# A two-layer encoder trunk with experts on one core: four of the 19 places for expert weights move into the mixer's weight buffers

## The diff under test

Four ring places (8 to 11) are put into the mixer's `raw`, which now lives as long as the kernel; the buffer outside the mixer keeps seven. SyncE fills them in the mixer, two after each half of `w_out` has been split, and the router then loads 12 to 18, so no piece waits for the gather. The row scale is no longer multiplied into the gathered rows: gate takes it as the scale of its silu, up in the product with the gate. Gathered rows have two buffers, which TensorE transposes directly. The table of hits is written in two halves. The loop over layers is written out in Python, so all names get the layer's number.

```diff
@@ mixer_block
-        raw = sb("raw", [2, KT, 512])
+        raw = T["raw"]
@@ mixer_block, sync
             for half in range(2):
+                sp.wait_ge(sem["lo_split"], KT * (N_IN + 1 + half))
+                for n in range(IN_ARENA + IN_RAW * half, IN_ARENA + IN_RAW * (half + 1)):
+                    load_piece(sp, l, T, args, sem, n)
                 c = slice(512 * half, 512 * half + 512)
@@ router_block, sync
-            for n in range(IN_ARENA, BEFORE):
+            for n in range(IN_MIXER, BEFORE):
@@
 IN_ARENA = 8
-BEFORE = 15
+IN_RAW = 2
+IN_MIXER = IN_ARENA + 2 * IN_RAW
+BEFORE = SLOTS
@@ place
-    return T["arena"][:, HALF_W * n:HALF_W * (n + 1)] if n < IN_ARENA else T["e_raw"][:, n - IN_ARENA, :]
+    if n < IN_ARENA:
+        return T["arena"][:, HALF_W * n:HALF_W * (n + 1)]
+    if n < IN_MIXER:
+        i, half = divmod(n - IN_ARENA, IN_RAW)
+        return T["raw"][:, i, :, :].rearrange("p k n -> p (k n)")[:, HALF_W * half:HALF_W * (half + 1)]
+    return T["e_raw"][:, n - IN_MIXER, :]
@@ expert_block, sync
-            sp.wait_ge(sem["gathered"], 16)
-            for n in range(BEFORE, SLOTS):
-                load_piece(sp, l, T, args, sem, n)
@@ expert_block, gpsimd
             gather(0)
+            pool.wait_ge(sem["weights_found"], 1)
             for q in range(1, PAIRS):
-                pool.wait_ge(sem["rows_scaled"], q)
+                pool.wait_ge(sem["gathered"], 16 * q)
+                if q >= 2:
+                    pool.wait_ge(sem["xh_turned"], q - 1)
                 gather(q)
@@ expert_block, tensor
-                pe.wait_ge(sem["rows_scaled"], q + 1)
+                pe.wait_ge(sem["gathered"], 16 * q + 16)
...
-            pe.wait_ge(sem["hit_ready"], 1)
             for n in range(2 * TT):
+                if n % TT == 0:
+                    pe.wait_ge(sem["hit_ready"], n // TT + 1)
@@ expert_block, scalar
-                act.activation(act_g[CAP:P, :], gu[e % 2][0:CAP, :], ACT.Silu).then_inc(sem["silu_done"], 1)
+                if e == 0:
+                    act.wait_ge(sem["scales_found"], 1)
+                act.activation(act_g[CAP:P, :], gu[e % 2][0:CAP, :], ACT.Silu, scale=scale_all[0:CAP, e:e + 1]).then_inc(sem["silu_done"], 1)
...
-                act.activation(xh[:], xg[:], ACT.Copy, scale=scale_of[:, q:q + 1]).then_inc(sem["rows_scaled"], 1)
@@ expert_block, vector
-                dve.tensor_tensor(hid[CAP:P, :], act_g[CAP:P, :], gu[e_par][CAP:P, :],
-                                  ALU.mult).then_inc(sem["hid_ready"], 1)
+                dve.scalar_tensor_tensor(hid[CAP:P, :], gu[e_par][CAP:P, :], scale_all[CAP:P, e:e + 1], act_g[CAP:P, :],
+                                         ALU.mult, ALU.mult).then_inc(sem["hid_ready"], 1)
...
-            dve.tensor_tensor(hit[:], spread(cst("rows"), 2 * TT), each(rk, P), ALU.is_equal).then_inc(sem["hit_ready"], 1)
+            for n in (0, TT):
+                dve.tensor_tensor(hit[:, n:n + TT, :], spread(cst("rows"), TT), each(rk[:, n:n + TT], P),
+                                  ALU.is_equal).then_inc(sem["hit_ready"], 1)
@@ trunk
-        with nc.Fori(0, DEPTH) as l:
+        for l in range(DEPTH):
```

More of the change, by code:

```diff
@@ L288, in sb @@
         def sb(name, shape, dt=F32):
-            return ctx.enter_context(nc.sbuf_tensor(name, [P] + shape, dt))
-        raw = sb("raw", [2, KT, 512])
+            return ctx.enter_context(nc.sbuf_tensor(f"{name}_{l}", [P] + shape, dt))
+        raw = T["raw"]
         w_hi = sb("w_hi", [RING, 512], F32R)
@@ L1405, in sb @@
         def sb(name, shape, dt=F32):
-            return ctx.enter_context(nc.sbuf_tensor(name, [P] + shape, dt))
-        xg = sb("xg", [D])
+            return ctx.enter_context(nc.sbuf_tensor(f"{name}_{l}", [P] + shape, dt))
+        xg_own = sb("xg", [D])
         xs = sb("xs", [KT, P])
-        with nc.sbuf_tensor("hit", [P, 2 * TT, P], F32R) as hit:
+        with nc.sbuf_tensor(f"hit_{l}", [P, 2 * TT, P], F32R) as hit:
             pass
-        xh = sb("xh", [D])
+        xg = [xg_own, sb("xg_hit", [D])]
         idx = sb("idx", [PAIRS], I32)
@@ L1425, in small @@
             return T["arena"][:, spare_at[0] - n:spare_at[0]]
-        token_of, empty, scale_of = small(PAIRS), small(PAIRS), small(PAIRS)
+        token_of, empty = small(PAIRS), small(PAIRS)
         weight_of, scale_all = small(NE), small(NE)
@@ L1464, in gather @@
             def gather(pair):
-                pool.indirect_dma_start(xg[:], None, T["rows"],
+                pool.indirect_dma_start(xg[pair % 2][:], None, T["rows"],
                                         bass.IndirectOffsetOnAxis(ap=idx[:, pair:pair + 1], axis=0),
                                         bounds_check=S - 1, oob_is_err=False).then_inc(sem["gathered"], 16)
-            pool.memset(xg[:], 0.0).then_inc(sem["rows_cleared"], 1)
+            pool.memset(xg[0][:], 0.0).then_inc(sem["rows_cleared"], 1)
             pool.wait_ge(sem["rows_cleared"], 1)
@@ L1473, in _ @@
             gather(0)
+            pool.wait_ge(sem["weights_found"], 1)
             for q in range(1, PAIRS):
-                pool.wait_ge(sem["rows_scaled"], q)
+                pool.wait_ge(sem["gathered"], 16 * q)
+                if q >= 2:
+                    pool.wait_ge(sem["xh_turned"], q - 1)
                 gather(q)
-            pool.wait_ge(sem["rows_scaled"], PAIRS)
+            pool.wait_ge(sem["xh_turned"], PAIRS)
             pool.dma_reset(range(sem["gathered"].num, sem["gathered"].num + 1))
@@ L1531, in turn_x @@
             def turn_x(q):
-                pe.wait_ge(sem["rows_scaled"], q + 1)
+                pe.wait_ge(sem["gathered"], 16 * q + 16)
                 for kt in range(KT):
-                    last = pe.transpose(xT[:, P * kt:P * kt + P], xh[:].rearrange("p (f k) -> p k f", k=KT)[:, kt, :],
+                    last = pe.transpose(xT[:, P * kt:P * kt + P], xg[q % 2][:].rearrange("p (f k) -> p k f", k=KT)[:, kt, :],
                                         ident)
@@ L1616, in high @@
                                    scale=weight_of[rows, b:b + 1]).then_inc(sem["y_hi_ready"], 1)
[L1618 to L1624, removed]
-                act.activation(xh[:], xg[:], ACT.Copy, scale=scale_of[:, q:q + 1]).then_inc(sem["rows_scaled"], 1)
             act.preload_act_table(ACT.Silu)
-            scale_rows(0)
             silu(0)
             for b in range(NE - 1):
-                if b % 2 == 0 and b < NE - 2:
-                    scale_rows(b // 2 + 1)
                 silu(b + 1)
@@ L1740, in _ @@
             link(dve.tensor_copy(scale_all[:], weights[:, 2 * NE:3 * NE]))
[L1741 to L1744, removed]
+            dve.tensor_tensor(scale_all[:], scale_all[:], weights[:, 3 * NE:4 * NE],
+                              ALU.add).then_inc(sem["scales_found"], 1)
             link(dve.tensor_copy(weight_of[:], weights[:, 0:NE]))
@@ L1762, in _ @@
             norm_inverse(dve, T, sem)
-EXPERT_SEMS = (["used", "idx_ready", "rows_cleared", "xh_turned", "rows_scaled", "gates_ready", "weights_found", "scales_found", "gathered", "xs_ready", "hit_ready", "tokens_found",
+EXPERT_SEMS = (["used", "idx_ready", "rows_cleared", "xh_turned", "gates_ready", "weights_found", "scales_found", "gathered", "xs_ready", "hit_ready", "tokens_found",
                 "silu_done", "hid_ready", "hid_turned", "hs_ready", "y_hi_ready", "y_lo_ready", "back_ready",
@@ L1787, in trunk @@
         sb("arena", [16512])
+        sb("raw", [2, KT, 512])
         T["final_w"] = T["arena"][:, 4 * HALF_W:4 * HALF_W + D]
@@ L1860, in trunk @@
         restart()
-        with nc.Fori(0, DEPTH) as l:
+        for l in range(DEPTH):
             mixer_block(nc, l, T, args, cst, sem)
             restart(loading=True)
[L1864 to L1871, removed]
+            with nc.sbuf_tensor(f"e_raw_{l}", [P, SLOTS - IN_MIXER, HALF_W], F32) as T["e_raw"], \
+                    nc.sbuf_tensor(f"at_{l}", [P, 2 * TT, 5 * NE], F32R) as T["at"], \
+                    nc.sbuf_tensor(f"row_scale_{l}", [P, TT], F32) as T["row_scale"], \
+                    nc.sbuf_tensor(f"rank_{l}", [P, TT, 2], F32) as T["rank"], \
+                    nc.sbuf_tensor(f"one_{l}", [P, 2 * TT, NE], BF16) as T["one"], \
+                    nc.sbuf_tensor(f"group_parts_{l}", [P, TT, NG], F32) as T["group_parts"], \
+                    nc.sbuf_tensor(f"e2_{l}", [P, TT], F32) as T["e2"], \
+                    nc.sbuf_tensor(f"ffn_w_rows_{l}", [P, KT], F32) as T["ffn_w"]:
                 router_block(nc, l, T, args, cst, sem)
```

## The program it belongs to

```python
for l in range(DEPTH):                                    # DEPTH = 2, 512 tokens, 1024 wide
    h = rmsnorm(x, norm_mix[l])
    z = h @ w_in[l]
    ...                                                   # three mixers: ya, yb, yc
    x = x + jnp.concatenate([ya, yb, yc], axis=-1) @ w_out[l]
    h = rmsnorm(x, norm_ffn[l])                           # a scale per row, then a weight per column
    x = x + hier_moe(h, ...)                              # 32 experts, 1024 -> 512 -> 1024, float32
return rmsnorm(x, norm_final)

def expert_block(xb, e):
    hb = jax.nn.silu(xb @ w_gate[e]) * (xb @ w_up[e])
    return hb @ w_down[e]
```

## Baseline

| | before |
|---|---|
| time, median of 3 (lowest to highest) | 1616.03 us (1612.98 to 1617.96) |
| profiled execution, its own time | 1615.47 us |
| its span | 1613.4 us |
| TensorE busy | 1476.3 us (92%) |
| VectorE busy | 756.1 us (47%) |
| ScalarE busy | 465.7 us (29%) |
| moved by DMA | 463.95 MB, mean 288 GB/s |
| PE waiting for `gate` or `up` pieces, both layers | 13.0 us + 6.6 us |

### Its profile

The page is one execution under the profiler, slowest core; times in us unless marked ns, Lnnn a source line. Parts: engine busy times, 40 slices in busy tenths (PEclk is TensorE's granted clock), DMA queues, the critical chain, the costliest instruction groups (busy, mean ns, idle before and its releaser), DMA issues. The chain is left out here.

```text
span 1613.4 us, 19844 instructions
## 1 busy us (share of the span) xinstructions
PE 1476.3 (92%) x7576; PEld 848.0 (53%) x7576; DVE 756.1 (47%) x1520; ACT 465.7 (29%) x844; POOL 48.4 (3%) x54
## 2 busy tenths in 40 slices
PE   5999999689999999999789999994999999989995
PEld 5788887533434343343377788884343434434332
DVE  3575556324534444334446746644244444533435
ACT  5534544312121211211244445533111112121112
POOL 1000000000000000000010000000000000000000
PEclk9999999889999999999989999997999999999998
DMA  6212117499999999999451212155999999999994
GB/s 213 92 57 80 42 52 287 158 386 418 420 419 418 419 418 419 419 420 419 203 197 40 79 59 92 53 235 214 409 418 419 419 420 418 419 420 418 420 419 176
DMA packets 87845, 463.95 MB, mean 288 GB/s; under 512 B 11200, under 2 KB 24256, under 8 KB 38336
## 3 DMA queue, kind: packets, MB, share of 16 engines
q1 hardware_dynamic: 83136, 454.22, 69.4%
q0 software_dynamic: 4608, 8.40, 1.4%
HBM read 464.67 MB, written 6.29 MB: 292 GB/s over the span
## 5 line engine op out<-in xcount | busy, mean ns | idle before, releaser
L1497 PE MATMUL pz<-e_raw,xs 128*64 128x512 f32 x1184 | 294.9, 603 | 13.0 <-DMA e_raw<-in_expert_w_up 13.0
L1670 DVE TENSOR_TENSOR x<-x,side 128x512 f32<-128x512 f32 x256 | 163.9, 683 | 266.0 <-PE side L1527 266.0
L1497 PE MATMUL pz<-arena,xs 128*64 128x512 f32 x864 | 225.0, 615 | 9.4 <-DMA arena<-in_expert_w_up 6.6
L1615 ACT ACTIVATE y_hi<-pz,arena 64x512 fp32r<-64x512 f32 x128 | 87.3, 682 | 325.3 <-PE side L1527 223.3
L1497 PEld LDWEIGHTS pz<-e_raw,xs 128*64 128x64 f32 x1184 | 88.0, 138 | 162.7 <-issue 160.1
L489 PE MATMUL pz<-w_hi,a_hi 128*128 128x384 f32 (+1 forms) x448 | 169.6, 379 | 3.7 <-ACT arena L795 1.7
L1604 ACT ACTIVATE act_g<-pz 64x512 f32<-64x512 f32 x64 | 37.7, 589 | 444.0 <-PE pz L1497 444.0
L489 PE MATMUL pz<-w_hi,a_lo 128*128 128x384 f32 (+1 forms) x448 | 162.2, 362 | 0.0
L489 PE MATMUL pz<-w_lo,a_hi 128*128 128x384 f32 (+1 forms) x448 | 161.7, 361 | 0.0
L937 DVE SCALAR_TENSOR_TENSOR w_lo<-raw,norm_w,w_hi 128x384 fp32r<-128x384 f32 (+1 forms) x128 | 81.4, 646 | 153.8 <-ACT w_hi L749 153.5
L1686 DVE SCALAR_TENSOR_TENSOR y_lo<-pz,arena,y_hi 64x512 fp32r<-64x512 f32 x128 | 96.0, 750 | 96.6 <-ACT y_hi L1615 94.5
(11 more groups left out here) (264 smaller groups left out, 1633.6 us busy)
## 6 DMA issues: line engine op xcount, KB each, us to landing
e_raw<-in_expert_w_gate SPq DMA_DIRECT2D x74, 1024.0 KB, 26.7
e_raw<-in_expert_w_up SPq DMA_DIRECT2D x74, 1024.0 KB, 27.0
e_raw<-in_expert_w_down SPq DMA_DIRECT2D x72, 1024.0 KB, 27.4
arena<-in_expert_w_down SPq DMA_DIRECT2D x56, 1024.0 KB, 27.0
arena<-in_expert_w_gate SPq DMA_DIRECT2D x54, 1024.0 KB, 27.0
arena<-in_expert_w_up SPq DMA_DIRECT2D x54, 1024.0 KB, 26.2
raw<-in_w_in SPq DMA_DIRECT2D x12, 1536.0 KB, 6.8
raw<-in_w_out SPq DMA_DIRECT2D x4, 2048.0 KB, 7.8
```

The source lines that it names most:

```text
L1497: last = pe.matmul(gu[e_par][CAP * w:CAP * w + CAP, :], xs[:, kt, CAP * e_par:CAP * e_par + CAP], source[w][:, 512 * k:512 * k + 512], sta ...
L1615: act.activation(y_hi[CAP * par:CAP * par + CAP, 512 * c:512 * c + 512], yp[rows, :], ACT.Copy, scale=weight_of[rows, b:b + 1]).then_inc(s ...
L1670: dve.tensor_tensor(to, to, sum_of(q, i), ALU.add).then_inc(sem["combined"], 1)
```

## Timing with the edit

The edit saved 0.62% of the run time.

| | before | after |
|---|---|---|
| time, median (lowest to highest), 5 runs each | 1615.13 us (1612.98 to 1617.96) | 1605.24 us (1603.16 to 1607.02) |
| ratio, with its 95% interval | | 0.9938 (0.9925 to 0.995) |
| profiled execution, its own time | 1615.47 us | 1605.52 us |
| its span | 1613.4 us | 1603.3 us |

What follows compares the result with a forecast made beforehand. The prediction took the expert part to be bound by its weight transfers. About 2.2 us a layer, 4.4 us in all, plus 1.1 us for the written-out loop made about 5.5 us: 1610.5 us, range 1603 to 1617.

Steps and rivals of the forecast that it cites:

- the stream of weights as the limit: Expert part: weight transfers run at 419 GB/s without a gap in its later half; TensorE waits 19.6 us over both layers.
- the transfers would stand still once the ring was full: Expert start: after the router's seven pieces land, transfers stop until the first gate-and-up half has been used.
- The feared loss of 5 us a layer: First experts: restarting from single freed units leaves gaps, ending at about 1621 us; slower by over 0.3% had chance 0.11.
- 2.2 us a layer forecast: Expert parts: earlier first use plus the second gather in the idle stretch save about 2.2 us a layer, 4.4 us in all.
- leaving out the scaling of the gathered rows: Expert start: scaling leaves the path to the first use, 1.15 us plus its hand-over, about 1.5 us.
- building the table of hits: Expert start: writing hits in halves gives up to 0.6 us of 1.23 us.
- a gather moved into the idle stretch: Expert start: the second gather, 0.26 MB, moves to where transfers stand still, 0.6 us at 419 GB/s.
- through at 340 us: Kernel before, expert start: four held-back pieces start near 330 and last until about 340, just when piece 19 is issued.
- 1.1 us on writing the loop out: Turn between layers: writing the loop out may take one or two us off; put at 1.1 us.

Runs made afterwards that it cites:

- the three kernels that hold pieces back: The kernel before (1615.13 us); it with only the layers written out (1612.22 us); the change with its ring as before (1609.88 us).
- four traces: The change traced twice (1605.24 and 1607.7 us), the change with the loop kept (1609.94 us), and with one-turn loops (1605.59 us).
- the change's two traces: The unaltered change against the kernel before, traced twice: first timing 1605.24 us, ratio 0.9938; timed again 1607.7 us, ratio 0.9944.

## Afterwards

### Why the time fell by more than was forecast

The cause of the 9.9 us is two gains of about equal size, read from one trace of each kernel: the turn between the two layers, 4.6 us, and the two expert parts, 4.4 us together. The mixers gave 0.6 us, and the rest lies in barriers and in the kernel's start and end. The forecast had the second gain at its right size, and the first at a quarter of it.

**What bounds the expert part: right.** The forecast took the stream of weights as the limit. After the change it still ran at 419 GB/s, and TensorE waited 22.6 us for weights against 19.6 us. The forecast that the transfers would stand still once the ring was full was right as well: early in layer 0's expert part, from 330 to 340 us, their share fell from 0.92 to 0.19. The feared loss of 5 us a layer from restarting on single freed places did not come: from 340 to 400 us their share was 1.01, at 413 GB/s (418 GB/s before).

**The expert parts' sum: 2.2 us a layer forecast, 1.9 and 2.5 us measured, and in part by luck.** The forecast's terms were about 1.5 us for leaving out the scaling of the gathered rows, up to 0.6 us for building the table of hits (which token goes to which expert) in halves, and 0.6 us for a gather moved into the idle stretch. They add up to as much as 2.7 us, not 2.2. The first two were to bring the first use of the ring about 2.1 us sooner. Counted from the start of the hits, gate and up began 0.8 and 1.1 us sooner, because TensorE then waited for the first gather to land (1.9 and 1.6 us). Piece 19, the first piece that needs a freed place, was issued only 0.4 and 0.5 us sooner (19.82 and 19.78 us after the hits, before 20.19 and 20.31).

The forecast also misread the kernel before. There the last four of the 19 pieces that fill the ring are held back until the first gather of token rows has landed. The forecast took these four pieces to be through at 340 us, just when piece 19 was issued, so that only an earlier first use could gain time. But between 330 and 340 us that kernel moved 3.65 MB, 365 GB/s for 10 us, and the four pieces and a gather are 4.46 MB, so by estimate the stream was some 0.8 MB or 1.9 us behind. In the three kernels that hold pieces back, the expert part ended 474.6 to 475.1 us after the first of them was issued, in all six layers, though piece 19 came anywhere from 18.5 to 20.9 us after the hits. What set the end there was the landing of the first gather, which releases these pieces, and not the first use. With the ring full and two gather buffers, the expert part ended 462.8 to 463.2 us after piece 19, in all eight layers of four traces, though piece 19 came from 19.0 to 21.5 us after the hits. So the change takes away the wait for the gather, and only then does the first use count. A term too large and a term left out cancelled.

**Two parts that only work together.** With the ring places put back as before but the rest of the change in, the kernel took 3.6 us less than before (ratio 0.9978, 0.9963 to 0.9993); with the row scaling, the single gather buffer and the undivided hits put back but the ring changed, also 3.6 us less. Both have the layers written out, and so the shorter turn. Their expert parts took 484.5 to 485.4 us, against 482.0 to 484.4 us in four traces with both parts and 484.7 to 485.7 us with neither. The first had an earlier use that met a stream not yet through with its held-back pieces. The second had a full ring that waited longer for its first use (0.8 and 1.1 us) and then took 1.2 and 0.8 us more to the end; its third gather ran beside the busy stream, which may be why.

**The turn: the step that failed.** The forecast put 1.1 us on writing the loop out; the turn, from layer 0's last reciprocal to the next mixer's first projection matmul, fell by 4.6 us, from 14.10 to 9.46 us. VectorE and ScalarE stood for 5.2 us in "issue", waiting for nothing that the profile shows, while the DMA view had four instruction transfers. With the layers written out there were none in that gap, and from the reciprocal's start to VectorE's next start it was 1.60 us instead of 5.42 us. With the loop put back and all else changed the gap was 5.90 us again, and the kernel took 4.2 us less than before (1609.94 us, ratio 0.9974, 0.996 to 0.9987) where the whole change took 9.0 to 9.9 us less. With each layer inside a loop of one turn, which never jumps back, the gap was 1.84 us and the ratio that of the change (0.9943 against 0.9944). So a loop's entry and end are not what costs. Address arithmetic is an unlikely cause of the gap, since the layer number enters only SyncE's loads and not VectorE's or ScalarE's work; what is left is the jump back.

That the fetch of instructions is what takes the time in the jump is read from the transfers and was not tried apart. The Trainium skill (Runtime: NRT & Kernel Launch, Instruction fetch mechanics) says that a taken branch to a target outside the pages held makes the engine wait for a DMA fetch of the target. This trace agrees: four instruction transfers, 0.04 MB, lie in the gap, and none do where the layers are written out. A further 0.8 us of the turn lies between the mixer's start and its first projection matmul; whether fetching or the address arithmetic of SyncE's loads caused it was not tried apart.

**What stays open.** Writing the layers out and nothing else was timed at 1.6 us less (4.0 less to 1.0 more), below the 4.8 us by which its trace shortens the turn. With the 4.2 us of the kernel that keeps the loop that makes 5.8 us, not the 9.0 to 9.9 us of the whole. Each of these figures is uncertain by 2 us or more, so the runs do not show whether the parts fail to add. In the one trace with only the layers written out, the expert parts are 1.5 us longer, and 1.3 us of that is the first gather's later landing. The landing scatters by itself: in the change's two traces, layer 1's transposes began 10.3 and 12.0 us after the hits. Whether the written-out layers also delay it is not shown.

### What to carry to other kernels

A loop over a few long layers can cost several microseconds at each jump back, here 3.8 to 4.6 us: look for idle time put down to "issue" with instruction transfers in it before pricing the loop. Where a saturated stream sets the end, find the issue from which the time to the end stays the same from run to run: here it was the first held-back piece before the change and the first refill after it, and an earlier first use gained 0.1 us while the held-back pieces still set the end. Count also the bytes still under way when the first place comes free. Here an earlier first use and an earlier load of the places paid only together, since whichever was later set the stream.

### What the runs showed of the hardware that was not expected

- With the jump back over a layer VectorE stood still for 3.8 us more (5.42 against 1.60 us between the same two operations), and with a one-turn loop for 0.24 us more (1.84 us).
- The first gather was issued 4.3 or 4.4 us after the hits in every trace that halves them, yet the transposes that wait for it began between 9.1 and 12.0 us after the hits, while 1 MiB weight transfers were under way.
- The same mixer took 284.5 to 289.1 us in layer 0 over eight traces; in the change's two traces the longer one had the lower mean granted clock, 0.98 against 0.99.
